# A hybrid diffusion trunk layer on eight cores: the WKV work as one stage of half-width tiles, the merge products as another

### What does this kernel compute?

```python
def step(s, inp):
    rt, wt, kt, vt, kkt, at = inp
    sa = jnp.einsum('dbhij,dbhj->dbhi', s, -kkt)
    s = s * wt[..., None, :] + sa[..., None] * (kkt * at)[..., None, :] + vt[..., None] * kt[..., None, :]
    return s, jnp.einsum('dbhij,dbhj->dbhi', s, rt)
...
g_m, g_r = jnp.split(jax.nn.sigmoid(gates), 2, axis=-1)
mix = (g_m * (y_m @ p['w_m_out']) + g_r * (y_r @ p['w_r_out'])) @ p['w_o']
x = x + gt1 * mix
h = rmsnorm(x, p['norm2_w']) * (1 + sc2) + sh2
```

### What does the change do?

`phase_blocks`, `phase_solve`, `phase_wkv_rest` and `phase_wkv_own` are replaced by one `phase_wkv`. Its unit is a tile of 128 tokens (two chunks) by four of the eight pairs, ten tiles in all, and `SEQ` gives the order of TensorE's steps on them, with four PSUM slots. The solve is done on VectorE alone, in three groups of tiles (four, four, two), each cut into five shares that stand ahead of named steps of VectorE's sequence. GpSimd adds the carried state to the state update's own term. The eight merge products and the four of the third modulation form a new `phase_merge` between `phase_low` and `phase_rwkv_in`; three of its weight blocks are loaded in `phase_low`. The scratch tensors are stored by pair and channel or token, in rows of whole partitions, and two more transposes per pair are made in `phase_rwkv_in`. In `phase_wkv_out` the output is turned by eight 128x128 transposes in place of 32 products of 64x64.

```diff
+FAR_UNITS, OWN_UNITS = (1, 2, 3), (0, SLOTS)
+TILES = tuple((half, u) for units in (FAR_UNITS, OWN_UNITS) for half in (0, 1) for u in units)
+N_TILES, N_FAR = len(TILES), 2 * len(FAR_UNITS)
...
+def phase_merge(nc, sem, io, g, y_chan, merge_w):
...
+        merge = Merge(nc, sem, ctx, g, y_chan, merge_w)
+        ada = Modulation(nc, sem, ctx, io, g, "ada3", (SHIFT2, SCALE2), slots=1, banks=1)
...
-
-            load(0)
-            load(1)
-            for n in range(ada.w.slots):
+            ada.w.load(sp, 0)
+            for t in range(merge.w.slots, merge.w.n):
+                merge.w.load(sp, t)
+                if t - merge.w.slots + 1 in beside:
+                    n = beside[t - merge.w.slots + 1] + 1
...
-                    if c not in cs:
-                        continue
-                    if c >= 2:
-                        pe.wait_ge(made, c - 1)
-                    for j in range(PAIRS):
...
+class Stored:
...
+        self.chan = chan[0:n].rearrange("(q j p t) -> q j p t", q=3, j=PAIRS, p=P)
+        self.chan_r = chan[n:n + own].rearrange("(d j p t) -> d j p t", d=2, j=PAIRS, p=P)
+        self.tok = tok.rearrange("(q j p t) -> q j p t", q=3, j=PAIRS, p=P)
+        self.val = val.rearrange("(j p t) -> j p t", j=PAIRS, p=P)
...
+def phase_wkv(nc, sem, io, g, carry, y, out_sem):
...
+        return [(x, c) for x in ("Z", "V", "T") for c in (a, b)] + turned + [(x, c) for x in ("X", "R", "W") for c in (a, b)]
+
+    stored = Stored(io)
...
+    SEQ = [(x, c) for c in range(N_TILES) for x in ("NT", "KT")]
+    for c in range(0, N_FAR, 2):
+        SEQ += applied(c, c + 1)
+    for i, key in enumerate(applied(N_FAR, N_FAR + 1) + applied(N_FAR + 2, N_FAR + 3)):
+        SEQ.append(key)
+        if i % 4 == 1 and i // 4 < FAR_STEPS:
+            SEQ += [("C", i // 4, d) for d in (0, 1)]
+    own = lambda n, *names: [(x, c) for x in names for c in (N_FAR + 2 * n, N_FAR + 2 * n + 1)]
+    SEQ += [("C", FAR_STEPS, d) for d in (0, 1)] + own(0, "RB", "RK", "XO")
...
+    BY_ACT = ("V", "X", "R", "W", "U", "Y")
+    RING = 4
...
+    SOLVE = {("NT", 5): ((0, 0),), ("NT", 6): ((0, 1),), ("NT", 7): ((0, 2),), ("NT", 8): ((0, 3),), ("NT", 9): ((0, 4),),
+             ("Z", 0): ((1, 0), (1, 1)), ("T", 0): ((1, 2),), ("Z", 2): ((1, 3),), ("T", 2): ((1, 4),),
+             ("Z", 4): ((2, 0), (2, 1)), ("T", 4): ((2, 2),), ("Z", 6): ((2, 3),), ("T", 6): ((2, 4),)}
...
+    A_RING, B_RING = 4, 2
...
+            def store_blocks(c):
+                sp.wait_ge(dve_done, DVE["NT", c])
+                for hb in range(4):
+                    rows, cols = slice(QB * hb, QB * hb + QB), slice(QB * (hb % 2), QB * (hb % 2) + QB)
+                    sp.dma_start(io["blk_m"][c, hb].rearrange("j (r c) -> r j c", c=QB),
+                                 nt[rows, c, :].rearrange("p (j w) -> p j w", w=WC)[:, :, cols]).then_inc(m_out[group_of(c)], 16)
...
+            def load_blocks(gr):
+                sp.wait_ge(m_out[gr], 16 * 4 * len(tiles_in(gr)))
+                src = io["blk_m"].rearrange("c h j e -> (c h j) e")
+                n = rows_in(gr)
...
+                    sp.dma_start(dst[kind, P // PAIRS * gr:P // PAIRS * gr + n // PAIRS], src).then_inc(w_out[gr], 16)
+                sp.wait_ge(w_out[gr], 16 * 2)
...
+            for c in range(A_RING):
+                load_first(c)
+            for c in (0, 1):
+                load_tok(c)
+            for c in range(N_TILES):
+                store_blocks(c)
+                if c + A_RING < N_TILES:
+                    load_first(c + A_RING)
+                if c == 4:
+                    load_blocks(0)
+                if c == 8:
+                    load_blocks(1)
+            sp.wait_ge(pe_done, PE["KT", N_TILES - 1])
+            for c in (N_FAR, N_FAR + 1):
+                load_own(c)
+            store_solved(0)
+            load_blocks(2)
+            for c in (0, 1, 2, 3):
+                load_ww(c)
+            for c in (2, 3):
+                load_tok(c)
+            store_solved(1)
+            for c in (4, 5):
+                load_ww(c)
+                load_tok(c)
+            for c in range(6, N_TILES, 2):
+                if c == 8:
+                    store_solved(2)
...
+            pool.memset(ww[:, :, :, :], 0.0).then_inc(zeroed, 1)
+            for k in range(STEPS):
+                for d in (0, 1):
...
+                    pool.wait_ge(act_done, ACTS["R", tile_pair(u)[1]])
+                    if k >= 2:
+                        pool.wait_ge(dve_done, DVE["C", k - 2, d])
+                    inner = both(kt, u, p)
+                    if k < FAR_STEPS:
+                        flag = g.p("gate_f" if d == 0 else "gate_b")[:, u - 1:u]
+                        pool.tensor_scalar(dst, inner, flag, None, ALU.mult).then_inc(flagged[d], 1)
+                        pool.wait_ge(flagged[d], k + 1)
+                        inner = dst
+                    if k == 0:
+                        pool.wait_ge(state_in, 16)
+                    else:
+                        pool.wait_ge(dve_done, DVE["C", k - 1, d])
+                    pool.tensor_tensor(dst, inner, s, ALU.add).then_inc(joined, 1)
...
+            def cross(key, *products):
+                db = at[key] % RING
+                for j in range(HALF_PAIRS):
+                    for two in (((0, 0), (1, 1)), ((0, 1), (1, 0))):
+                        for i, (lhs, rhs) in enumerate(products):
+                            for a, b in two:
+                                last = pe.matmul(ps[HEADS[b], db, a, WC * j:WC * j + WC], lhs(a, b, j), rhs(a, b, j),
+                                                 start=(i == 0), stop=(i == len(products) - 1))
+                return last
...
+            for n, key in enumerate(SEQ):
+                x, c = key[0], key[1]
+                if n >= RING:
+                    old = SEQ[n - RING]
+                    if old[0] in BY_ACT:
+                        pe.wait_ge(act_done, ACTS[old])
+                    else:
+                        pe.wait_ge(dve_done, DVE[old])
+                if x == "NT":
+                    pe.wait_ge(chan_in[c % A_RING], 16 * A_LOADS * (c // A_RING + 1))
+                    last = cross(key, (chan(a_slot(c)[:, B_HAT]), chan(a_slot(c)[:, A_HAT])))
+                elif x == "KT":
+                    last = cross(key, (chan(a_slot(c)[:, K_HAT]), chan(a_slot(c)[:, A_HAT])))
+                elif x == "Z":
+                    pe.wait_ge(ww_in[c % B_RING], 16 * 4 * (c // B_RING + 1))
...
+            def solve(gr, share):
...
+                def chosen(dst, src, plain, swap):
+                    then(dve.tensor_scalar(dst, src, plain, None, ALU.mult))
+                    return dve.scalar_tensor_tensor(out=dst, in0=swapped(src), scalar=swap, in1=dst, op0=ALU.mult, op1=ALU.add)
...
+                    dve.wait_ge(u_in[gr], 16)
+                    if gr >= 2:
+                        dve.wait_ge(w_out[gr - 2], 16 * 2)
+                    then(chosen(v, u, forth, back))
+                ks = list(range(QB - 1, 0, -1))
+                size = -(-len(ks) // SOLVE_PARTS)
+                for k in ks[size * share:size * share + size]:
+                    p = part[rows, 0:k * (QB - k)].rearrange("p (i c) -> p i c", c=QB - k)
+                    then(dve.tensor_tensor(p, v[:, 0:k, k:k + 1].to_broadcast([n, k, QB - k]),
+                                           w[:, k:k + 1, k:QB].to_broadcast([n, k, QB - k]), ALU.mult))
+                    then(dve.tensor_tensor(w[:, 0:k, k:QB], w[:, 0:k, k:QB], p, ALU.add))
+                if share == SOLVE_PARTS - 1:
+                    chosen(u, w, back, forth).then_inc(solved, 1)
+                    chosen(v, w, forth, back).then_inc(solved, 1)
+                    dve.wait_ge(solved, 2 * gr + 2)
 
             over = lambda f: f.unsqueeze(2).unsqueeze(3).to_broadcast([P, OTHERS, 2, PAIRS])
...
+            for key in DVE:
+                for gr, share in SOLVE.get(key, ()):
+                    solve(gr, share)
+                x, c = key[0], key[1]
+                dve.wait_ge(pe_done, PE[key])
+                if x in ("NT", "KT", "RB", "RK", "Z"):
+                    dst = heads({"NT": nt[:, c, :], "KT": kt[:, c, :], "RB": rb[:, c % 2, :], "RK": rk[:, c % 2, :],
+                                 "Z": z[:, c % 2, :]}[x])
+                    kind = {"NT": STRICT, "KT": STRICT, "RB": UPTO, "RK": UPTO, "Z": BETWEEN}[x]
+                    ins = dve.tensor_tensor(dst, res(key), wmask(c, kind), ALU.mult)
...
+                    k, d = key[1:]
...
+                    dve.wait_ge(joined, 2 * k + d + 1)
+                    if k < FAR_STEPS:
+                        flag, decay = g.p("gate_f" if d == 0 else "gate_b")[:, u - 1:u], keep[:, d, 2 * u + p - first, :]
+                        dve.scalar_tensor_tensor(out=mid, in0=res(key), scalar=flag, in1=mid, op0=ALU.mult, op1=ALU.add)\
+                           .then_inc(parted, 1)
+                    else:
```

(144 more changed lines are left out.)

649 lines of the change are left out of this document (227 added, 422 removed).

### Where does the old version spend its time?

How to read it: one execution, slowest core, us unless ns; L and a number is a source line. 1 busy time by engine, 2 the same in 40 slices (tenths; PEclk the granted TensorE clock), 3 DMA queues, 4 the chain that set the end, 5 groups by cost and what they waited for, 6 DMA issues and landing times. The chain is left out here.

```text
span 1216.8 us, 15880 instructions; the slowest of 8 cores (1191.5 to 1216.8 us)
## 1 busy us (share of the span) xinstructions
PE 928.9 (76%) x6529; PEld 591.8 (49%) x6529; DVE 575.7 (47%) x889; ACT 273.6 (22%) x498; POOL 262.5 (22%) x213
## 2 busy tenths in 40 slices
PE   5879998796788689988954879704784586779996
PEld 2457776663444344444423554304784586334442
DVE  0549899623598437667660127971113543110001
ACT  0053223213322126545641000000110012110001
POOL 1064433203273004222220007941002000000000
PEclk9778889969888799999875889957887798989998
DMA  9422222074662514546338779327958603955681
GB/s 282 154 80 71 69 71 86 18 250 99 235 171 101 182 45 142 166 136 203 87 85 254 226 234 324 114 78 152 195 83 170 109 3 115 345 243 175 246 310 70
DMA packets 154632, 187.99 MB, mean 155 GB/s; under 512 B 114624, under 2 KB 132352, under 8 KB 147008
## 3 DMA queue, kind: packets, MB, share of 16 engines
q1 hardware_dynamic: 154560, 186.98, 51.1%
HBM read 162.02 MB, written 24.94 MB: 154 GB/s over the span
## 5 line engine op out<-in xcount | busy, mean ns | idle before, releaser
L138 PE MATMUL rw_pa<-h,rw_w 128*128 128x512 f32 (+1 forms) x384 | 132.1, 503 | 5.3 <-PEq L2231 5.3
L246 PE MATMUL ada_ps<-ada_w,ada_wide 128*128 128x512 f32 x192 | 97.1, 666 | 30.1 <-DMA ada_w<-in_w_ada 30.1
L510 DVE SCALAR_TENSOR_TENSOR cv_acc<-cv_pad,vec,cv_acc 128x512 f32<-128x512 f32 (+1 forms) x96 | 111.1, 1157 | 3.4
L138 PEld LDWEIGHTS rw_pa<-h,rw_w 128*128 128x128 f32 x384 | 66.1, 201 | 65.2 <-issue 65.2
L130 PE MATMUL cv_ps<-h_hi,cv_w_hi 128*128 128x512 f32 x192 | 83.7, 436 | 12.0 <-POOL h_lo L381 10.8
L114 POOL TENSOR_TENSOR cv_w_lo<-cv_w_raw,cv_w_hi 128x1024 fp32r<-128x1024 f32 x24 | 66.0, 2752 | 122.2 <-ACT cv_w_hi L110 122.2
L145 PE MATMUL ff_pu<-up_w,h 128*128 128x512 f32 x176 | 79.2, 605 | 8.9 <-DMA up_w<-in_w_gu 6.0
L130 PE MATMUL cv_ps<-h_hi,cv_w_lo 128*128 128x512 f32 x192 | 81.0, 422 | 0.0
L130 PE MATMUL cv_ps<-h_lo,cv_w_hi 128*128 128x512 f32 x192 | 80.9, 422 | 0.0
L246 PEld LDWEIGHTS ada_ps<-ada_w,ada_wide 128*128 128x128 f32 x192 | 40.1, 214 | 80.4 <-issue 77.0
L145 PEld LDWEIGHTS ff_pu<-up_w,h 128*128 128x128 f32 x176 | 33.6, 194 | 52.8 <-issue 42.7
(11 more groups left out here) (342 smaller groups left out, 1794.4 us busy)
## 6 DMA issues: line engine op xcount, KB each, us to landing
ada_w<-in_w_ada SPq DMA_DIRECT2D x12, 2048.0 KB, 14.2
up_w<-in_w_gu SPq DMA_DIRECT2D x11, 2048.0 KB, 12.2
mo_w<-in_w_m SPq DMA_DIRECT2D x8, 2048.0 KB, 10.1
rw_w<-in_w_rkv SPq DMA_DIRECT2D x8, 1664.0 KB, 7.0
cv_w_raw<-in_w_xbc SPq DMA_DIRECT2D x24, 512.0 KB, 3.4
dn_w<-in_w_down SPq DMA_DIRECT2D x11, 1024.0 KB, 6.7
dt_z_w<-in_w_z SPq DMA_DIRECT2D x4, 2048.0 KB, 14.1
mx_w<-in_w_ro SPq DMA_DIRECT2D x4, 2048.0 KB, 21.0
```

The lines of the kernel that those rows point to most:

```text
L138: last = pe.matmul(out, w[:, k, :], x[:, k, cols], start=(k == 0), stop=(k == KD - 1))
L246: last = pe.matmul(self.ps[:, n % self.banks, :], self.wide[:, k, :], wt[:, k, :], start=(k == 0), stop=(k == KD - 1))
L510: dve.scalar_tensor_tensor(out=dst, in0=src, scalar=wi, in1=dst, op0=ALU.mult, op1=ALU.add)\
```

### What were the times without the change?

| | |
|---|---|
| timed runs, median (lowest to highest) | 1205.1 us (1200.36 to 1206.6) |
| the profiled execution: span of its slowest core (core 0) | 1216.8 us |
| the same execution, fastest core (core 7) | 1191.5 us |
| TensorE busy, share of the span | 928.9 us, 76% |
| VectorE busy | 575.7 us, 47% |
| GpSimd busy | 262.5 us, 22% |
| DMA, mean over the span | 155 GB/s |

### What was predicted before the run?

TensorE was to bound the merge stage, and DRAM trips, VectorE's first solve group, then TensorE's steps with waits the WKV stage. Merge 96 + WKV 295 + projections 2 - removed 374 = +19, about 1223 us, range 1185 to 1260.

### Did it help?

Faster: a run takes 1.1% less time than it did.

| | before | after |
|---|---|---|
| timed runs, median | 1213.58 us (20 runs) | 1204.64 us (20 runs) |
| ratio after/before | | 0.9892, 95% interval 0.9853 to 0.9931 |
| start of the SSD output stage to the projections' first store | 62.9 us | 154.6 us |
| from there to the end of the projections | 183.4 us | 182.2 us |
| WKV: four stages, or one | 371.0 us | 268.8 us |

The kernel is 1.1% faster, about 13 us by the ratio; the forecast was 1223 us against 1205, slower. A ratio leaves out the runs in which one die was slowed at a lower clock, while the medians take in all runs, so it is not the quotient of the two medians. The stage times are medians over the eight cores of one profiled execution each, between the first DMA issues of the stages. They sum to -12 us: +92 for the merges in the open, -102 for the WKV work, the rest near nothing.

A forecast was written before the change was run, and what follows sets the result against it.

The forecast's parts named there:

- The merge stage: New stage ahead of the projections: 192 products of 128x512 become the path, 89 us, about 96 with start, last loads and barrier.
- What falls away: The four old WKV stages, 77.3, 98.9, 88.5 and 109.3 us, leave the path entirely: 374.0 us.
- The head of the WKV stage: WKV stage up to its first far step: blocks' DRAM trip, first group's solve, result's DRAM trip; about 105 us.
- the first group: First part of VectorE's solve in the WKV stage: 40 us, beginning about 45 us in, after four tiles' blocks return from DRAM.
- Then 118 steps, 147 us of TensorE, with waits for shares of the solve, for tiles in a ring of two and for the last chain, about 190.: WKV stage after its first 105 us: TensorE's remaining steps and their waits, about 190 us of the stage's 295.
- the forecast's own price: TensorE in the WKV stage: 62.11 us per 1728 small matmuls, so 159 us for about 138 steps of 32.
- The waits: WKV stage after its first 105 us: TensorE waiting for solve shares, tiles in a ring of two and the last chain.
- The projections stage: Larger stores and two extra transposes in the projections stage add about 2 us.
- strongest way to end faster: WKV stage: solve shares and DRAM trips hide under TensorE; stage 250 us, time about 1178; faster by over 0.5% given 0.26.

### Why was the prediction wrong?

The forecast was 1223 us (its sum of +19 on 1205.1 makes 1224), slower; measured was a ratio of 0.9892 of the kernel after to the kernel before, faster by about 13 us.

**The merge stage (forecast 96 us): right.** 192 matmul instructions of 128x512, of which 128 ran before behind VectorE's solve and 64 between the chunks' blocks, became the path. The stretch in which they now stand grew by 91.7 us, with TensorE busy 88.03 of 89.70 us. On the kernel before, with this stage alone split off and nothing else changed, it cost 91.6 us and the kernel rose by 5.4%, as the stages that it was taken from gave back 23.

**What falls away (forecast 374 us): right.** The four stages of the recurrence that the change replaces were 371.0 us by the median core. With the merges taken out they were still 347.8 us, so 23 us of the 371 were not WKV work.

**The head of the WKV stage, up to the first step that uses a result of the solve (forecast 105 us): right in sum, 106.8 measured, in part by luck, as its terms were off against each other.** The solve was mis-sized: the first group was 30.3 us of VectorE and not 40. It could start 48 us into the stage and not 45, it took 36 us with the evictions between its shares, and the trip through DRAM behind it took 22 us and not 20. The first group lies fully in the open: with the products of the solve left out the head lost 22.6 us.

**The step that failed: "Then 118 steps, 147 us of TensorE, with waits for shares of the solve, for tiles in a ring of two and for the last chain, about 190."** This part, all that stands behind the head, took 161.1 us, and these 29 us turned the sign. TensorE's time was sized too high, in two ways.

- The sum itself was off. At the forecast's own price, 62.11 us for 1728 instructions or 159 us for 138 steps, 118 steps are 136 us and not 147. That is 11 of the 29 us. Without this slip the forecast would still have been slower, by 8 us, so the slip alone did not turn the sign.
- The price was wrong for the new order. TensorE was busy 112.7 us and not 136. The forecast took one price for every step, that of the kernel before. But the new kernel's crossed steps, where a product goes from either half of the rows to either half of the columns, use all four 64x64 quadrants of the array and take 0.48 us at the full clock. A straight step, the only kind before, takes 0.93. By these prices the 46 crossed ones of the 118 save 21 of the 23 us, an estimate. With all crossed products done twice, TensorE was busy 24 us longer there and the part took 195.9 us, though extra pauses are in that. With the straight steps' neighbours sent to two PSUM banks they stayed at 0.93 us, so the bank is not what makes the difference. The Trainium skill says the same in "TensorEngine Tiling (Array Packing)", section Tiling Modes: in the 64x64 mode there are four tiles that operate independently and can load weights and multiply in parallel. By that rule the crossed steps should take half of the straight ones, and the trace agrees (0.48 against 0.93).
- The waits, 43 us forecast, came to 48.4 us (161.1 less 112.7), of which a median of 8.6 us is idle time inside steps, which the forecast did not have. The shares of the solve, 43 us of products in the second and third group, cost only 7 to 10 us where they stand: that is what the part lost with them left out.

**The projections stage (forecast +2 us): measured -1.2 us by the median core, next to nothing.**

The forecast's strongest way to end faster was that the solve's shares and trips to DRAM fall almost wholly under TensorE's steps and the stage takes 250 us. It took 268.8, and this was half right: the shares did, the trips in the head did not.

**The main cause of the measured outcome.** The WKV work (the recurrence without the merge and modulation products) fell from 347.8 us in four stages to 268.8 in one, 79 us. That and the 23 us moved away outweigh the 92 us that the merges cost in the open. Two parts of the 79 were shown by undoing them: with the second and third group of the solve put back in front of the far steps the stage took 29.6 us more, and with the scratch data in rows of 256 B and twice as many loads 26 us more, where rows and loads were not tried apart. The cheap crossed steps are a third, shown in direction by doubling them, with a size of about 15 us estimated only. These need not add. The fewer starts of stages, and the loads that no longer wait for a stage to end, were not tried by themselves.

### What carries over to other kernels?

Price a small product by the quadrants of the array that its neighbours in the order use, not by the average of another kernel's: the same 32 instructions cost 0.48 or 0.93 us. A long chain on VectorE can be cut into shares and laid under another engine's steps. Two of three groups all but vanished that way (43 us of products for 7 to 10 us), but the group that everything waits for stays in the open, and that is where the next gain lies. Work used as a filler under such a chain is dear to move: 3 us came back to the solve stage from which the eight merge products were taken and 21 to the stage that lost the modulation products, while the two together cost 92 us in the open.

### What did the runs show of the hardware that was not expected?

TensorE pauses at fixed places of its instruction stream. In dense runs of 64x64 instructions there are pauses of 0.3 to 3.1 us from one start to the next in the middle of a step, where no semaphore is waited for. In the changed kernel eight such places pause on all eight cores, and any two neighbouring places lie 126 to 128 matmul instructions apart, each with its weight load, or a multiple of that. With the crossed steps doubled there are more places, at the same distances. Some in that kernel (core 3) stand beside records of the instruction queue, each a transfer of 16,384 B, so (start us, length):

```
pause  893.51 1.80    transfer  892.79 1.13
pause  897.23 1.63    transfer  896.41 1.11
pause  900.75 1.84    transfer  900.05 1.05
```

Behind the first far step they came to a median of 10.3 us in the changed kernel (3776 matmul instructions) and 35.2 us with the crossed steps doubled (5248). The page's instruction queue moved 55 packets in the one and 71 in the other, 16 more for 4224 more instructions, or 264 to a packet, which is about two for each of the 126 to 128. This fits pauses where one block of instructions ends and the next begins. That TensorE waits there for the transfer is argued and not shown: no run took the transfers away, and over all cores only 141 of 191 pauses of the doubled kernel and 35 of 87 of the changed one had a transfer under way at the pause or in the 0.3 us before it. The Trainium skill, "Runtime: NRT & Kernel Launch", section Instruction fetch mechanics, says that instructions come in blocks of 16 KiB and that crossing a block is "mostly hidden"; the block size agrees with the records. If the pauses are these crossings, they were not hidden here, at 15 ns per instruction.
